# Nine of the low parts of the split weights move from GpSimd to VectorE

### What is the reference?

```python
xn = rmsnorm(x, norm_g[0])
q, k, v, gate = jnp.split(xn @ sb_w_in, 4, axis=-1)
# per block of queries: z = q k^T * scale; a = strict(exp(log_beta + later sums)); o = a @ v
x = x + (o * jax.nn.silu(gate)) @ sb_w_out
xn = rmsnorm(x, norm_g[1])
b_gate, c_gate, u, gate = jnp.split(xn @ sc_w_in, 4, axis=-1)
y = causal_conv(c_gate * u, conv_w) + conv_b      # 3 taps, per channel
x = x + (b_gate * y * jax.nn.silu(gate)) @ sc_w_out
```

### What was edited?

The nine parts are made by VectorE, each where its number puts it among VectorE's other low parts. GpSimd's loop over the low parts is gone, and with it the second semaphore: whoever waits for a part waits for one count.

```diff
--- before.py
+++ after.py
@@ -61,7 +61,6 @@
 LATE_SLOTS = HALVES
 LATE_KT = KT // LATE_SLOTS
 SPLITS = 4
-POOL_PART = 5
 AHEAD = range(SPLITS)
 BEHIND = range(SPLITS, HALVES)
 UNITS = ((0, 6), (6, 11), (11, 16))
@@ -150,11 +149,6 @@
 
 def key_order(g):
     return START_ORDER if g == 0 else KEY_ORDER
-
-
-def by_pool(n):
-
-    return HALVES * W_GATE <= n < HALVES * W_IN1 and n % HALVES == POOL_PART or n == HALVES * (W_GATE + 1) - 1
 
 
 def added_part(m):
@@ -255,7 +249,7 @@
         squared, tree_steps, ssq_done = sem("squared"), sem("tree_steps"), sem("ssq_done")
         rs_steps, rs_root = sem("rs_steps"), sem("rs_root")
         x_gained, x_hi, x_lo = sem("x_gained"), sem("x_hi"), sem("x_lo")
-        w_hi, w_lo, w_lo_pool, w_used = sem("w_hi"), sem("w_lo"), sem("w_lo_pool"), sem("w_used")
+        w_hi, w_lo, w_used = sem("w_hi"), sem("w_lo"), sem("w_used")
         q_read, q_t, q_ready = sem("q_read"), sem("q_t"), sem("q_ready")
         qp_ready, qp_hi, qp_lo = sem("qp_ready"), sem("qp_hi"), sem("qp_lo")
         z_done, z_read, softplus, sp_done = sem("z_done"), sem("z_read"), sem("softplus"), sem("sp_done")
@@ -305,10 +299,7 @@
 
         def wait_low(engine, n):
 
-            if by_pool(n):
-                engine.wait_ge(w_lo_pool, sum(by_pool(m) for m in range(n + 1)))
-            else:
-                engine.wait_ge(w_lo, sum(not by_pool(m) for m in range(n + 1)))
+            engine.wait_ge(w_lo, n + 1)
 
         def low_part(engine, n, w, i):
             return engine.tensor_tensor(wl[:, n % SPLITS, :], raw_part(w, i), wh[:, n % SPLITS, :].bitcast(F32), ALU.subtract)
@@ -424,15 +415,6 @@
                     pool.wait_ge(tree_steps, TREE * n + step)
                     to = tree[:, 0:width] if step < TREE - 1 else acc[:, t, :]
                     pool.tensor_tensor(to, tree[:, 0:width], tree[:, width:2 * width], ALU.add).then_inc(tree_steps, 1)
-            def w_low_parts(w):
-                for i in range(HALVES):
-                    n = HALVES * w + i
-                    if by_pool(n):
-                        pool.wait_ge(w_hi, n + 1)
-                        low_part(pool, n, w, i).then_inc(w_lo_pool, 1)
-
-            for w in range(W_GATE, W_END):
-                w_low_parts(w)
 
         @block.scalar
         def _(act):
@@ -691,9 +673,8 @@
             def w_low(w, parts):
                 for i in parts:
                     n = HALVES * w + i
-                    if not by_pool(n):
-                        dve.wait_ge(w_hi, n + 1)
-                        low_part(nc.vector, n, w, i).then_inc(w_lo, 1)
+                    dve.wait_ge(w_hi, n + 1)
+                    low_part(nc.vector, n, w, i).then_inc(w_lo, 1)
 
             def inverse_rms(chain, sums, inv):
 
```

### What did one profiled run look like?

How to read it: one execution, slowest core, us unless ns; L and a number is a source line. 1 busy time by engine, 2 the same in 40 slices (tenths; PEclk the granted TensorE clock), 3 DMA queues, 4 the chain that set the end, 5 groups by cost and what they waited for, 6 DMA issues and landing times.

```text
span 690.7 us, 10551 instructions; the slowest of 8 cores (679.9 to 690.7 us)
## 1 busy us (share of the span) xinstructions
PE 645.6 (93%) x4522; PEld 569.1 (82%) x4522; DVE 377.5 (55%) x514; ACT 330.9 (48%) x408; POOL 55.6 (8%) x36
## 2 busy tenths in 40 slices
PE   6987989999999899998999995999999999999786
PEld 5787779989998698997998973658999999999453
DVE  4559974463265652441531433996465464553897
ACT  4553674262363655641522533774434434343684
POOL 0268000000000301010010010210000000000000
PEclk9979999999999999999999998999999999999999
DMA  8994599346167747478549999999999999999991
GB/s 252 322 313 131 155 279 298 122 169 197 55 213 215 250 123 207 160 233 253 184 158 303 341 325 324 331 343 338 337 335 324 338 336 341 335 324 340 336 356 49
DMA packets 32437, 178.65 MB, mean 259 GB/s; under 512 B 3012, under 2 KB 11332, under 8 KB 11844
## 3 DMA queue, kind: packets, MB, share of 16 engines
q1 hardware_dynamic: 27872, 173.06, 76.3%
q10 hardware_dynamic: 4520, 4.94, 2.4%
HBM read 177.46 MB, written 0.52 MB: 258 GB/s over the span
## 4 chain that ended last, share of the span: by engine, by line
PE 63%; DMA 23%; DVE 11%; ACT 2%; issue 1%; SPq 0%; DVEq 0%; ACTq 0%
PE ps L1088 12%; PE ps L1287 10%; DMA late_ring<-w_wide 9%; DVE w_low L314 6%; PE ps L1263 6%; PE ps L1103 6%; PE ps L1154 5%; PE ps L1075 5%; DMA ring<-w_k 5%; PE ps L1077 4%; PE ps L1076 4%; DMA ring<-w_v 3%; DMA x<-x_own 3%; PE ps L1206 3%; PE ps L1237 3%; DMA ring<-w_wide 2%
## 5 line engine op out<-in xcount | busy, mean ns | idle before, releaser
L314 DVE TENSOR_TENSOR w_low<-ring,w_high 128x1024 fp32r<-128x1024 f32 x90 | 109.0, 1240 | 66.9 <-ACT w_high L446 66.9
L446 ACT CAST w_high<-ring 128x1024 fp32r<-128x1024 f32 x96 | 97.9, 1046 | 47.2 <-PE ps L1088 20.5
L314 DVE TENSOR_TENSOR w_low<-late_ring,w_high 128x1024 fp32r<-128x1024 f32 x64 | 76.9, 1233 | 39.1 <-ACT w_high L446 39.1
L446 ACT CAST w_high<-late_ring 128x1024 fp32r<-128x1024 f32 x66 | 66.3, 1043 | 53.9 <-PE ps L1103 28.6
L1263 PEld LDWEIGHTS ps<-u,ring 128*128 128x128 f32 x512 | 78.4, 194 | 10.9 <-DMA ring<-w_v 4.8
L1154 PEld LDWEIGHTS ps<-q_scaled,ring 128*128 128x128 f32 x512 | 73.1, 200 | 10.2 <-DMA ring<-w_k 5.3
L1263 PE MATMUL ps<-u,ring 128*128 128x68 f32 x512 | 74.4, 262 | 3.5 <-DMA ring<-w_v 3.5
L1154 PE MATMUL ps<-q_scaled,ring 128*128 128x68 f32 x512 | 71.4, 275 | 5.2 <-DMA ring<-w_k 4.6
L1287 PEld LDWEIGHTS ps<-x_gained,late_ring 128*128 128x128 f32 x576 | 66.7, 192 | 1.4
L1287 PE MATMUL ps<-x_gained,late_ring 128*128 128x68 f32 x576 | 66.1, 274 | 0.0
L1088 PE MATMUL ps<-w_high,xq_high 128*68 128x512 f32 x128 | 54.0, 422 | 6.9 <-DVE w_low L314 3.8
(11 more groups left out here) (151 smaller groups left out, 1260.3 us busy)
## 6 DMA issues: line engine op xcount, KB each, us to landing
ring<-w_wide SPq DMA_DIRECT2D x48, 1024.0 KB, 11.8
late_ring<-w_wide SPq DMA_DIRECT2D x33, 1024.0 KB, 24.3
late_ring<-w_n SPq DMA_DIRECT2D x18, 1024.0 KB, 23.0
ring<-w_k SPq DMA_DIRECT2D x16, 1024.0 KB, 7.6
ring<-w_v SPq DMA_DIRECT2D x16, 1024.0 KB, 8.0
extra_ring<-w_wide SPq DMA_DIRECT2D x15, 1024.0 KB, 26.9
ring<-w_n SPq DMA_DIRECT2D x8, 1024.0 KB, 25.4
extra_ring<-w_n SPq DMA_DIRECT2D x6, 1024.0 KB, 27.1
```

The lines of the kernel that those rows point to most:

```text
L314: return engine.tensor_tensor(wl[:, n % SPLITS, :], raw_part(w, i), wh[:, n % SPLITS, :].bitcast(F32), ALU.subtract)
L446: nc.scalar.copy(wh[:, n % SPLITS, :], raw_part(w, i)).then_inc(w_hi, 1)
```

### How fast was the old version?

| what | value |
|---|---|
| timed runs, median | 687.79 us |
| profiled execution, its own time | 692.84 us |
| its span on the slowest core | 690.7 us |
| spans of the eight cores | 679.9 to 690.7 us |
| TensorE busy (PE) | 645.6 us, 93% |
| VectorE busy (DVE) | 377.5 us, 55% |
| ScalarE busy (ACT) | 330.9 us, 48% |
| GpSimd busy (POOL) | 55.6 us, 8% |
| DMA, 234 to 363 us of the span | 62% busy, 195 GB/s |
| DMA, 363 to 640 us of the span | 99 to 100% busy, 323 to 336 GB/s |
| low parts on POOL | 9, 2.4 to 3.7 us each |
| low parts on DVE, from the two largest rings | 1240 and 1233 ns on average |

### What was predicted before the run?

Where the change acts, TensorE, waiting for low parts or VectorE's token halves, was taken to set the end, with DMA queues full from 363 to 640 us; 0.9 + 0.2, about 1.0 us, off 687.79 gave 686.8 us, range 685.4 to 688.4.

### What happened to the run time?

The kernel needs nearly the same time, 0.44% less.

The kernel became faster, by three times what was forecast. Over 12 runs each the ratio to the kernel before is 0.9956, 95% interval 0.9939 to 0.9973: of 687.79 us that is 3.0 us less (1.9 to 4.2), about 684.8 us, just under the forecast range. The profiled execution took 687.19 us.

A forecast was written before the change was run, and what follows sets the result against it.

The forecast's parts named there:

- the collision and its price: First gate block: GpSimd's part and VectorE's token half do not overlap; with one queue the weighted sums begin about 0.9 us earlier.
- what the wait did to TensorE's clock: First gate block: TensorE loses 2.27 us waiting for GpSimd's part, then 0.54 us on the token half; no clock effect counted.
- the first output: First output's blocks: a loss in the second block against about 1.4 us given back in the last, counted as 0.2 us gain.
- a late TensorE in the second block: First output, second block: VectorE makes the sixth part near 433.6 us; TensorE starts it about 0.75 us late, 1.2 in all.
- the end of the collision in the last: First output, last block: VectorE's 2.63 us part no longer meets GpSimd's 2.93 us part, which gives back about 1.4 us.
- The strongest way to a slower kernel: Value-weight waits swallow the early gain; TensorE 1.2 us late in each later output block: about 689.4 us; slower by over 0.2%: 0.10.

### Why was the prediction wrong: the place was right, a term was missing?

**The main cause.** Most of the gain comes from the first gate block, where TensorE sat idle for 2.27 us until GpSimd had made the last part (1.08 us where VectorE makes it), and behind that wait TensorE's clock fell to half on some cores. With the two parts of that block alone moved to VectorE the kernel took 0.9932 of the time before (0.9904 to 0.9961), with the other seven alone 0.9989 (0.9964 to 1.0015); the full change gave 0.9956 (0.9939 to 0.9973), which is 3.0 us of 687.79. The first figure would be 4.7 us (2.7 to 6.6), which the full change does not confirm; the mean span of a core was 1.9 and 2.8 us shorter with the pair moved, in two sessions, and 0.9 and 1.0 us with the other seven. One part does most of it: with only the last part of that block moved, TensorE's wait fell from 2.27 to 1.20 us, the last token half (the low halves of the normalised tokens, which the weighted sums need) came 0.95 us sooner, no core's clock fell, and the mean span of a core was 1.6 us shorter.

**Right: the collision and its price.** The prediction read that GpSimd and VectorE took turns, and that with one queue the weighted sums would begin 0.9 us earlier. They did by 1.07 us, on every core; 0.12 us of it comes from the sixth part of the block, which the prediction had not counted. The same part takes 1.22 us on VectorE and took 2.4 to 3.7 on GpSimd; a low part of VectorE that met one of GpSimd's took 2.63 us instead of 1.22, and the last token half 3.97 instead of 2.35. The Trainium skill, "GPSIMD Engine Reference", section "Key points", says that GpSimd shares its SBUF interfaces with VectorE and contends with VectorE instructions that have two SBUF inputs; the trace agrees, since both these forms have two and both lost most of the time for which GpSimd was at work beside them (1.41 of 1.55 us, and 1.62 of 1.82).

**The step that failed: what the wait did to TensorE's clock.** The prediction counted the wait of 2.27 us at its length and put what comes behind it at nothing, without a reason. As it ended, or up to 1.3 us later, five of the eight cores of the profile before fell to the lower of TensorE's two levels, 1.2 instead of 2.4 GHz, for 3.4 or 6.8 us, and their first group of weighted sums took 0.67 to 2.69 us longer than the 20.82 us of the other three; the mean over the eight is 0.74 us. That it is the idle wait was shown both ways. With extra products in that wait, and all parts left on GpSimd, the token half came no sooner but no core fell; with the part made twice on VectorE and GpSimd idle, the wait was 2.35 us and three of eight cores fell. In time the fall is worth 0.74 us or more: with eight or ten such products in the wait the mean span of a core was 1.5 and 1.1 us shorter than that of the kernel before (95% intervals 0.9 to 2.3 and 0.3 to 1.7); if it is more, where the rest arises is not shown. With the part made twice, in the kernel after the change, the mean span was only 0.7 us shorter than before the change, no more than the other seven parts give by themselves. Over all traces the clock fell on 20 of 32 cores that had waited 2.27 to 2.35 us there, and on none of 48 that had waited 1.22 us or less. The Trainium skill, "TensorE: Matmul & The Clock Gate", section "What's actually happening", says that the throttled clock is the default and that activity releases it; the trace agrees: after a pause the clock was 0.5, and it came back while the sums ran.

**How it was missed.** The prediction read one core, the slowest of the profile, which happened to be among the three without a fall. The granted clock of all eight cores over this one stretch would have shown it. The kernel ends with its slowest core, so a cost that strikes some cores of an execution, and others in the next, belongs in the sum even when the core at hand was spared.

**Right in sign, by luck: the first output.** The prediction set a late TensorE in the second block (1.2 us) against the end of the collision in the last (1.4 us) and kept 0.2 us; the four blocks became 0.32 us shorter. Both terms were misread. The product at 432.88 us, by which TensorE seemed to want the second block's sixth part, belongs to the fifth; the sixth part's begin at 433.57 us, when VectorE could have it ready, and after the change TensorE waited only 0.2 us in these blocks on the slowest core. And of VectorE's 1.4 us in the last block TensorE had lost only 0.2 to 0.3 us: before the change its eighth part began 1.55 to 1.72 us after the seventh, afterwards 1.38 to 1.40. With the seven parts alone moved the four blocks were 0.32 us shorter as well; that the mean span of a core was then 0.9 and 1.0 us shorter is not explained by this. The strongest way to a slower kernel, 1.2 us late in each of the three blocks behind the first, did not come; three times 1.2 us would also have been 3.6 us, not the 1.6 us that the prediction put down.

**The sum.** Forecast: 0.9 + 0.2, about 1.0 us. Shown in the stages where the change acts, on the mean core of one profile each: 1.07 + 0.74 + 0.32 = 2.13 us; on a core that had lost most to the clock, 1.07 + 2.69 + 0.32 = 4.1 us. The measured 3.0 us (1.9 to 4.2) lies between. By the mean spans of a core the gate block (1.9 and 2.8 us) and the other seven parts (0.9 and 1.0 us) add up to 2.8 and 3.7 us, and some 1.1 to 1.5 us of the gate block's share is the clock, by the kernels with the wait filled. The two profiles differ by another 1.8 us in waits for weights (0.63 us among the weighted sums, 1.14 us in layer 1). With all nine parts on GpSimd and only the wait filled, these stretches were as short as after the change (131.96 us where the kernel before had 132.83, and 153.80 where it had 155.00), and so they were with either share of the nine parts moved alone. They differ from one execution to the next, the execution profiled before the change was itself some 3 us longer than that kernel's mean, and no run ties these waits to the change.

### What carries over to other kernels?

A wait of TensorE has two prices: its length, and what the clock does behind it. Where a wait of some 2 us stands ahead of dense TensorE work, look at the granted clock of that stretch on every core, not on the slowest alone. And before a helper engine is given one part of a chain, see whether that part is the last one awaited: here moving seven of nine such parts shortened the mean span of a core by 0.9 to 1.0 us, and moving one, the last awaited, by 1.6 us.

### What was not expected of the hardware?

The fall is not the same on every core or in every execution: with the same wait of 2.27 us, five, seven and five of the eight cores fell in three traces, for 3.4 or 6.8 us, at a cost of 0.6 to 2.8 us. And eight products that nobody reads (1.95 us, which left 0.49 us of the wait idle) kept the clock up on all eight cores.
